# Two fused transformer blocks: the first norm by tokens, layer rows behind the head tile, a plain residual, layers written out on ScalarE and VectorE, PSUM padding and weight splits moved

### What is the reference?

```python
# first block
mod = silu(c) @ w_ada + b_ada                     # 6 x 1024
h = rmsnorm(x, g_pre_mix) * (1 + scale_m) + shift_m
proj = h @ w_in
...
x = x + gate_m * rmsnorm(mixed, g_post_mix)       # the residual
h = rmsnorm(x, g_pre_ffn) * (1 + scale_f) + shift_f
x = x + gate_f * rmsnorm(expert_choice_moe(h), g_post_ffn)
# second block, for l in range(2)
x = x + 0.5 * swiglu(rmsnorm(x, norm_ffn1), w_up, w_down)
x = x + hybrid_mixer(rmsnorm(x, norm_mix), ...)
x = x + 0.5 * swiglu(rmsnorm(x, norm_ffn2), w_up, w_down)
```

### Which lines change?

The sums of squares of the first norm are taken by tokens on ScalarE (a Square with an accumulated sum for each block of 128 tokens), x is scaled before it is transposed, and TensorE makes neither the sums nor the spread row; the gains' vector c gets its Silu behind these. The transposes of the layer rows go behind the head tile. The residual is written in the natural order of features over x; the permuted copy is made later, for the experts' gathers alone, and one group of the transposes goes ahead of those of the affinities. The layer loop is written out on ScalarE and VectorE (TensorE's already was). Of the PSUM banks, the four left empty ahead of the second feed-forward part become two ahead of the down projections of each feed-forward part. Three splits are made earlier.

```diff
         for name, _, w in groups:
-            if name == ("a", 1, 0):
-                at += -sum(self.width) % BANKS
+            if name[0] == "dn" and name[2] == 0:
+                at += -sum(self.width) % BANKS // 2
...
             pe.wait_ge(consts_ready, 1)
-            pe.wait_ge(x_loaded, 16)
-            for c in range(KD):
-                for t in range(TT):
-                    mm = pe.transpose(bank[1 + c // 2][:, S * (c % 2) + P * t:S * (c % 2) + P * (t + 1)],
-                                      x_t[:, t, P * c:P * (c + 1)], ident[:])
-                if c % 2:
-                    mm.then_inc(xT_done, 1)
             pe.wait_ge(rows_loaded, 16 * len(FIRST_ROWS))
             pe.transpose(bank[0][:, 0:n_first], rows_in[0:n_first, 0, :],
                          ident[0:n_first, 0:n_first]).then_inc(colsT_done, 1)
+            for t in range(TT):
+                pe.wait_ge(x_ready, t + 1)
+                for c in range(KD):
+                    mm = pe.transpose(bank[1 + c // 2][:, S * (c % 2) + P * t:S * (c % 2) + P * (t + 1)],
+                                      x_wide_[:, t, P * c:P * (c + 1)], ident[:])
+                    if t == TT - 1 and c % 2:
+                        mm.then_inc(xT_done, 1)
             pe.wait_ge(consts_ready, 2)
-            square_sums(sq_ready, 1, 5, ms_done)
-            spread_columns(rstd_ready, 1, bank[5], TT, rstd_spread)
...
                 if i:
-                    pe.wait_ge(scaled_ready, 1)
                     warm(5)
...
+            head_tile()
             layer_columns()
-            head_tile()
...
-                    mm = pe.transpose(tokens_turned(t)[:, P * k:P * (k + 1)], x_wide_[:, t, P * k:P * (k + 1)], ident[:])
+                    mm = pe.transpose(tokens_turned(t)[:, P * k:P * (k + 1)], x_t[:, t, k::KD], ident[:])
...
+            chunks_out(0)
             for t in range(TT):
                 pe.wait_ge(aff_ready, t + 1)
                 mm = pe.transpose(bank[6][0:E, P * t:P * (t + 1)], aff[:, t, :], ident[:])
             mm.then_inc(affT_done, 1)
-            pe.wait_ge(x_natural, TT)
-            for b in range(4):
+            for b in range(1, 4):
                 chunks_out(b)
...
+            pe.wait_ge(x_permuted, TT)
             def expert(e, j, turn):
...
+            act.activation(table[:], mean_d[:], ACT.Sqrt)
+            act.wait_ge(x_loaded, 16)
+            for t in range(TT):
+                act.activation(x_tok_[:, D * t:D * (t + 1)], x_t[:, t, :], ACT.Square, scale=D ** -0.5,
+                               accum_out=ms_col[:, t:t + 1]).then_inc(squares_done, 1)
+                act.wait_ge(squares_done, t + 1)
+                act.activation(std[:, t:t + 1], ms_col[:, t:t + 1], ACT.Sqrt, bias=EPS).then_inc(std_ready, 1)
             act.wait_ge(cols_ready, 1)
...
-            for b in range(4):
-                act.wait_ge(x_ready, b + 1)
-                act.activation(h[:, 2 * b:2 * b + 2, :], mixin[:, 2 * b:2 * b + 2, :], ACT.Square).then_inc(sq_ready, 1)
-            root(5, 1)
+            for b in (2, 3):
+                act.wait_ge(xT_done, b + 1)
+                act.copy(mixin[:, 2 * b:2 * b + 2, :].rearrange("p c t -> p (c t)"), bank[1 + b]).then_inc(scaled_ready, 1)
...
-            with act.Fori(0, LAYERS) as l:
+            for l in range(LAYERS):
...
                             layer_root(3 * l + (i + 1), i == 2)
+                            split(("upa", f, 1), l)
                         silu(2 * j)
                         silu(2 * j + 1)
-                        split(("upa", f, j + 1) if j < 4 else ("upab", f), l)
+                        if j:
+                            split(("upa", f, j + 1) if j < 4 else ("upab", f), l)
...
                     act.activation(table[:], mean_d[:], ACT.Sqrt)
+                    split(("dn", f, 1), l)
                     u_high(10)
...
+            for t in range(TT):
+                dve.wait_ge(std_ready, t + 1)
+                step(dve.reciprocal(rstd_col[:, t:t + 1], std[:, t:t + 1]))
+                dve.tensor_scalar(x_wide_[:, t, :], x_t[:, t, :], rstd_col[:, t:t + 1], None, ALU.mult).then_inc(x_ready, 1)
...
-            rstd = inverse_root(1, bank[5])
-            dve.wait_ge(x_ready, 4)
-            dve.tensor_tensor(mixin, mixin, rstd.unsqueeze(1).broadcast_to([P, KD, S]), ALU.mult).then_inc(scaled_ready, 1)
...
-                dve.scalar_tensor_tensor(out=x_wide_[:, t, :].rearrange("p (k q) -> p q k", k=KD),
-                                         in0=gated.rearrange("p (q k) -> p q k", k=KD), scalar=rstd,
-                                         in1=x_t[:, t, :].rearrange("p (q k) -> p q k", k=KD), op0=ALU.mult,
+                dve.scalar_tensor_tensor(out=x_t[:, t, :], in0=gated, scalar=rstd, in1=x_t[:, t, :], op0=ALU.mult,
                                          op1=ALU.add).then_inc(x_added, 1)
...
-            with dve.Fori(0, LAYERS) as l:
+            for l in range(LAYERS):
...
-                split(("proj", 4), l, (0,))
+                split(("proj", 4), l)
                 dve.wait_ge(pool_sums, l + 1)
...
-                split(("proj", 4), l, (1,))
```

More of the change, by code:

```diff
@@ L525, in block_kernel @@
             sem("att_pT_ready"), sem("att_done"))
-        mixed_taken, squares_done, x_natural = sem("mixed_taken"), sem("squares_done"), sem("x_natural")
+        mixed_taken, squares_done, x_permuted = sem("mixed_taken"), sem("squares_done"), sem("x_permuted")
         gain_rows_loaded, mixed_gain_ready, mixed_done = (
@@ L922, in head_tile @@
             def head_tile():
-                pe.wait_ge(x_ready, 4)
+                pe.wait_ge(scaled_ready, 4)
                 name = ("win", 3)
@@ L1248, in _ @@
                     expert(turn * TOGETHER + (j + 1), j + 1, turn)
-            square_sums(sq_ready, 5, 0, ms_done)
-            spread_columns(rstd_ready, 2, bank[0], TT, rstd_spread)
+            square_sums(sq_ready, 1, 0, ms_done)
+            spread_columns(rstd_ready, 1, bank[0], TT, rstd_spread)
             def keep_warm(dst, w, n):
@@ L1481, in root @@
                 act.activation(std[:, 0:TT], both_tokens(b), ACT.Sqrt, bias=EPS).then_inc(std_ready, 1)
+            act.wait_ge(consts_ready, 2)
+            act.activation(table[:], mean_d[:], ACT.Sqrt)
[5 more added lines that the diff above has]
+                act.activation(std[:, t:t + 1], ms_col[:, t:t + 1], ACT.Sqrt, bias=EPS).then_inc(std_ready, 1)
             act.wait_ge(cols_ready, 1)
@@ L1516, in _ @@
             act.wait_ge(gains_ready, 1)
-            act.wait_ge(scaled_ready, 1)
+            act.wait_ge(scaled_ready, 4)
             for k in range(KD):
@@ L1621, in _ @@
             att_weights(6)
+            split_first(("wout", 0), (1,))
             evict(11)
-            split_first(("wout", 0), (1,))
             att_copy(5)
@@ L1654, in mixed_root @@
                 squares_of(3 * t + 1, mixed(t)[:, 512:1024], xT_[:, 512:1024])
-                act.wait_ge(squares_done, 3 * t + 2)
+                act.wait_ge(squares_done, TT + 3 * t + 2)
                 act.wait_ge(mixed_taken, 3 * t + 2)
@@ L1662, in x_root @@
                 act.wait_ge(x_added, t + 1)
-                squares_of(3 * t + 2, x_wide_[:, t, :], x_t[:, t, :])
-                act.wait_ge(squares_done, 3 * t + 3)
+                squares_of(3 * t + 2, x_t[:, t, :], x_wide_[:, t, :])
+                act.wait_ge(squares_done, TT + 3 * t + 3)
                 act.activation(std_col[:, 2 * t + 1:2 * t + 2], ms_col[:, 3 * t + 2:3 * t + 3], ACT.Sqrt,
@@ L1688, in _ @@
             for t in range(TT):
-                act.copy(x_t[:, t, :].rearrange("p (q k) -> p q k", k=KD),
-                         x_wide_[:, t, :].rearrange("p (k q) -> p q k", k=KD)).then_inc(x_natural, 1)
+                act.copy(x_wide_[:, t, :].rearrange("p (k q) -> p k q", k=KD),
+                         x_t[:, t, :].rearrange("p (q k) -> p k q", k=KD)).then_inc(x_permuted, 1)
             act.wait_ge(logits_done, 2)
@@ L1731, in _ @@
                 act.activation(h[:, 2 * b:2 * b + 2, :], moe_acc[:, 2 * b:2 * b + 2, :], ACT.Square).then_inc(sq_ready, 1)
-            root(0, 2)
+            root(0, 1)
             def next_input(k, gain, buffer):
@@ L1791, in ffn @@
                         if c + 1 < KD:
-                            split(("dn", f, c + 1), l)
+                            if c:
+                                split(("dn", f, c + 1), l)
                         elif after:
@@ L1921, in _ @@
             relf, relint = rel, reli.bitcast(I32)
+            dve.wait_ge(consts_ready, 1)
+            step(dve.tensor_reduce(first_rows[:], ident[:, 0::32], AX.X, ALU.add))
+            for t in range(TT):
+                dve.wait_ge(std_ready, t + 1)
+                step(dve.reciprocal(rstd_col[:, t:t + 1], std[:, t:t + 1]))
+                dve.tensor_scalar(x_wide_[:, t, :], x_t[:, t, :], rstd_col[:, t:t + 1], None, ALU.mult).then_inc(x_ready, 1)
+                if t == 0:
```

(13 more changed lines are left out.)

### Where does the old version spend its time?

The page is one execution under the profiler, slowest core; times in us unless marked ns, Lnnn a source line. Parts: engine busy times, 40 slices in busy tenths (PEclk is TensorE's granted clock), DMA queues, the critical chain, the costliest instruction groups (busy, mean ns, idle before and its releaser), DMA issues.

```text
span 2289.3 us, 30404 instructions
## 1 busy us (share of the span) xinstructions
PE 1956.7 (85%) x12514; PEld 1402.9 (61%) x12514; DVE 1051.6 (46%) x1247; ACT 688.8 (30%) x771; POOL 35.0 (2%) x25
## 2 busy tenths in 40 slices
PE   7998766676666666766799999999999999999999
PEld 6775222222222222222488899988888889998887
DVE  5753000000000000000387677877768767787776
ACT  3543000000000000000244448453444444845344
POOL 0100000000000000000000002000000000200000
PEclk9997788878888888788899999999999999999999
DMA  8787999999999999999854655555575565555554
GB/s 317 275 303 317 428 428 427 429 428 429 427 430 427 429 427 429 428 429 428 327 184 149 200 175 188 174 188 189 142 223 184 150 200 175 187 175 178 190 152 131
DMA packets 232943, 658.17 MB, mean 288 GB/s; under 512 B 6356, under 2 KB 121476, under 8 KB 208260
## 3 DMA queue, kind: packets, MB, share of 16 engines
q1 hardware_dynamic: 232836, 656.67, 74.9%
HBM read 655.60 MB, written 1.05 MB: 287 GB/s over the span
## 4 chain that ended last, share of the span: by engine, by line
issue 78%; PE 19%; DVE 1%; DMA 1%; POOL 1%; SPq 0%; ACT 0%; DVEq 0%; POOLq 0%; ACTq 0%
PE psum L1291 3%; PE psum L1292 2%; PE psum L1313 2%; PE psum L1314 2%; PE psum L1395 2%; PE psum L1315 2%; PE psum L1396 1%; DVE ring_r L2319 1%; PE psum L966 1%; PE psum L968 1%; PE psum L967 1%; PE psum L853 0%; DMA ring<-in_w_out_dram 0%; PE psum L1362 0%; DMA work<-in_pool_scale_dram 0%
## 5 line engine op out<-in xcount | busy, mean ns | idle before, releaser
L2319 DVE TENSOR_TENSOR ring_r<-ring,ring_r 128x2048 fp32r<-128x2048 f32 (+2 forms) x182 | 452.8, 2519 | 101.0 <-ACT ring_r L1726 100.3
L1291 PE MATMUL psum<-work_r,ring_r 128*128 128x512 f32 x1280 | 452.8, 399 | 5.2 <-DVE ring_r L2319 5.2
L1726 ACT CAST ring_r<-ring 128x2048 fp32r<-128x2048 f32 (+2 forms) x180 | 360.2, 2041 | 286.3 <-PE psum L1396 120.9
L1292 PE MATMUL psum<-work_r,ring_r 128*128 128x256 f32 x1280 | 359.5, 281 | 0.0
L1291 PEld LDWEIGHTS psum<-work_r,ring_r 128*128 128x128 f32 x1280 | 240.5, 188 | 66.2 <-issue 6.3
L1198 PE MATMUL psum<-ring,work 128*32 128x512 f32 x1280 | 193.8, 734 | 96.2 <-DMA ring<-in_w_up_e_dram 70.9
L1313 PE MATMUL psum<-work_r,ring_r 128*128 128x256 f32 x928 | 263.3, 284 | 2.5 <-DVE ring_r L2319 2.5
L1314 PE MATMUL psum<-work_r,ring_r 128*128 128x256 f32 x928 | 262.2, 283 | 0.0
L1315 PE MATMUL psum<-work_r,ring_r 128*128 128x256 f32 x928 | 261.9, 282 | 0.0
L1395 PE MATMUL psum<-work_r,ring_r 128*128 128x512 f32 x704 | 247.3, 396 | 2.7 <-DVE ring_r L2319 2.7
L1292 PEld LDWEIGHTS psum<-work_r,ring_r 128*128 128x128 f32 x1280 | 241.8, 189 | 0.0
(11 more groups left out here) (324 smaller groups left out, 2138.3 us busy)
## 6 DMA issues: line engine op xcount, KB each, us to landing
ring<-in_w_down_e_dram SPq DMA_DIRECT2D x47, 2048.0 KB, 40.4
ring<-in_w_gate_e_dram SPq DMA_DIRECT2D x42, 2048.0 KB, 40.4
ring<-in_ffn_w_up_dram SPq DMA_DIRECT2D x41, 2048.0 KB, 7.9
ring<-in_w_up_e_dram SPq DMA_DIRECT2D x38, 2048.0 KB, 40.5
work<-in_w_up_e_dram SPq DMA_DIRECT2D x26, 2048.0 KB, 40.5
ring<-in_w_in_dram SPq DMA_DIRECT2D x25, 2048.0 KB, 8.0
work<-in_w_gate_e_dram SPq DMA_DIRECT2D x22, 2048.0 KB, 40.8
ring<-in_ffn_w_down_dram SPq DMA_DIRECT2D x32, 1408.0 KB, 7.1
```

The source lines that it names most:

```text
L1291: pe.matmul(dst, w_hi[:, k, cols], h_both(k), start=(k == 0), stop=False)
L1292: mm = pe.matmul(dst[:, 0:S], w_lo[:, k, cols], h_hi_[:, S * k:S * (k + 1)], start=False, stop=(k == KD - 1))
L1726: act.copy(hi_unit(name, unit), raw_unit(name, unit)).then_inc(hi_ready, 1)
L2319: dve.tensor_tensor(lo_unit(name, unit), raw_unit(name, unit), hi_unit(name, unit).bitcast(F32), ALU.subtract).then_inc(lo_ready, 1)
```

### What were the times without the change?

| what | before |
|---|---|
| median of three runs | 2285.84 us (2285.41 to 2285.99) |
| the profiled execution, its own time | 2291.06 us |
| its span in the trace | 2289.3 us |
| TensorE busy over the span | 85% |
| VectorE, ScalarE busy | 46%, 30% |
| start, 0 to 40 us: TensorE busy, DMA share | 29.63 us, 0.96 |
| 80 to 180 us: TensorE busy, DMA share | 99.07 us, 0.80 |
| experts, 400 to 1100 us: TensorE busy, DMA share | 471.20 us, 1.01 |
| layers, 1120 to 1410 us: TensorE busy, DMA share | 284.93 us, 0.57 |
| layers, 1410 to 1700 us: TensorE busy, DMA share | 286.59 us, 0.55 |
| the residual of the second token block (L2235) | 186.38 to 188.38 us |

### Faster or slower?

Change in run time: -1.3%.

| what | before | after |
|---|---|---|
| median of the timed executions | 2285.62 us (2283.47 to 2285.99, 4) | 2256.98 us (2252.20 to 2258.66, 4) |
| ratio to before, 95% interval | | 0.9867 (0.9845 to 0.9889) |
| the profiled execution, its own time; span | 2291.06 us; 2289.3 us | 2257.25 us; 2255.5 us |
| TensorE busy over the span | 85% | 86% |

The kernel became 28.6 us faster by the medians and 30.4 by the ratio; forecast were 17.

A forecast was written before the change was run, and what follows sets the result against it. TensorE was taken to bound the start and the layers, DMA the experts between. Gains of 7 + 1 + 5 + 2 + 2 = 17 us from 2285.8 gave 2269 us, range 2262 to 2277 us.

The forecast's parts named there:

- the sum for the layers: Layers: 5 us from the padding, 2 from the fifth mixer tile's earlier split, 2 from waits in the up projections.
- The start: Ahead of the experts: gains at 31.5 us, not 37.13; 7 of 8.6 us counted, plus 1 for residual and chunk transposes.
- The experts: Between start and layers: bound by DMA, begin when first gate products free slots, so the start's gain is carried through.
- The padding: Layers: second feed-forward part's two 2.7 us waits for the mixer's last bank go with padding ahead of down projections; 5 us.
- The waits for split weights in the up projections: Layers: of 5.2 us, longest 2.4 us at the loop's turn, written-out layers and the earlier split take 2 us.
- The earlier split of the fifth mixer tile: Mixer in the layers: splitting this tile earlier takes most of 2.5 us of waits, counted as 2 us.

### Why was the prediction wrong?

Forecast were 8 us from the start and 9 us from the layers, 17 together, 2269 us. Measured were 28.6 us. The step that failed is the sum for the layers, which was sized at less than half: the layers' part of the change alone took 20.4 us off (13.1 to 27.9), and in the traces their span fell from 1145.4 to 1124.1 us. That is the main cause of the outcome: TensorE, which sets the time of the layers, stood still in 14 places for 15.8 us and now does in 3 for 3.7. The forecast left a row of 2.7 us of these waits out and took the others at their printed length, while each wait costs some 0.25 us more than is printed and the longest ones also a stretch of low clock.

- **The start, forecast at 7 us up to the experts and 1 us around the residual and the router: right.** Products that no longer wait for the first norm began at 11.89 us, from then on the `w_ada` tiles paced them, and the gains came at 31.69 us, forecast 31.5. The head tile began 8.5 us earlier and the tile behind it 7.2 us. The residual in plain order took 1.29 us in place of 2.00. The way from the end of the output projection to the first gather became 1.1 us shorter. With the start's part of the change alone the kernel took 0.9960 of before, 9.2 us less (5.3 to 13.1). The two traces show 12.5 us, but most of the surplus is a fall of TensorE's clock between 140 and 165 us of the trace before (0.86 of full speed), with a wait of 0.93 us. The fall is no property of the old start: another kernel with the old start had 1.00 there, and one with the new start had 0.86 between 140 and 150 us. The experts passed all of it on, as forecast.
- **The padding, forecast at 5 us: the mechanism right, the term too small.** The two waits of 2.7 us ahead of the second feed-forward part were counted bare. With the old padding put back into the changed kernel, 9.4 us came back by the ratios and 8.7 us by the layers' span. Its two waits, 2.3 us each as printed, made the mixer 2.7 us longer; behind them TensorE's clock was at 0.57 and 0.63 of full speed over 4 us, which made the products there 1.8 and 1.7 us longer. So one such wait cost about 4.45 us. The clock fell behind five of the eight such waits, of 2.3 to 2.7 us, that the traces of four kernels hold; in the kernel before it fell behind the second alone. What decides between the two was not found.
- **What the low clock costs a product.** Behind the wait of before at 2090 us a pair of products, of 512 and 256 columns, has its starts 0.43 and 0.21 us apart; at the upper level a pair takes 346.7 or 353.3 ns. The Trainium skill, "TensorE: Matmul & The Clock Gate", in the section "Wait — 56ns, not 53.3ns?", gives from one product's start to the next the columns over 1.2 GHz for the cold array: an estimate of 640 ns for the pair. The trace agrees. For the warm array it gives the columns over 2.4 GHz and about 2.5 ns more, an estimate of 325 ns for the pair. Here the traces differ, and the measurement decides.
- **The waits for split weights in the up projections, forecast at 2 us of 5.2: too small.** Of 5.2 us in four waits, 0.7 us in one is left. Writing the loops out alone, which took VectorE's idle 5.26 us at the loop's turn away, brought the four waits to two of 1.6 us together and the kernel to 0.9979, 4.8 us less (1.1 to 8.5). The forecast saw the wait at the turn but not that each small copy ahead of the split is slower inside the loop, in the first layer too (0.37 us from start to start against 0.24 written out).
- **The down projections, forecast at nothing: missed.** They waited 0.7 us in each of four places for the split of their second tile. The change has ScalarE make that split ahead of the last high half of the products' input, and all four waits went, 2.7 us. Their row stood among the same waits as the rows that were summed.
- **The earlier split of the fifth mixer tile, forecast at 2 us of 2.5: wrong, it gave nothing.** Two waits of 0.83 and 0.44 us in each layer became one of 1.48 us. The forecast read both as waits for the fifth tile; the second was for the sixth, and it was the one that counted. VectorE splits the first low half of the sixth tile while GpSimd multiplies 2560 columns, in 7.63 us before and 7.85 us after, where such a split takes 2.28 us when GpSimd is idle. It ended 7.88 us after GpSimd's start in both, and TensorE began on the sixth tile 58.25 and 58.23 us into the mixer. In one trace, of the changed kernel with one product added to the layers' first feed-forward parts, the two met in the other order in the second layer: the split took 2.28 us, GpSimd's product 7.88 us in place of 5.72, TensorE did not wait there, and the mixer was 1.8 us shorter. So the overlap with GpSimd's product set this wait. The Trainium skill, "SBUF — State Buffer", in its section on the two separate sides, says that VectorE with two operands in SBUF and a GpSimd instruction that reads SBUF hold their shared ports one at a time and the loser is fully blocked; the traces agree, with 5.72 + 2.28 = 8.0 us near the 7.85 and 7.88 seen.
- **The pace of the products, not thought of.** Between the two traces another 4.3 us came from it: the up projections of both second parts took 110.93 us in place of 113.07, without a wait in either kernel. It can't be put down to one line of the change. The kernel with only its layers changed had the quick pace in the same places as the changed kernel, but other places of kernels with other parts of the change had it too; and with one small product more in the changed kernel three of the four feed-forward parts ran at the other pace. The same layers behind the old and the new start differed as well, in four of eight runs of up and down projections. What is shown is that clock, banks and operands do not fix the pace; how much of the 28.6 us in the medians is pace stays open, as a trace exists of one execution of each kernel.

In the two traces the layers' 21.3 us are so 12.1 us of waits, 4.3 us of pace, some 1.7 us of cold clock behind the second padding wait (the first took none in that execution), and 3.2 us more. Most of these are what a wait costs beyond its printed length: down projections that ran at the slow pace in both traces took 63.10 us with a printed wait of 0.67 us and 62.18 without, 0.92 us for 0.67, and the first product behind such a wait has 0.31 us to the next start in place of 0.23. At 0.25 us each, the 11 waits fewer make some 2.7 us, an estimate.

### What carries over to other kernels?

On an engine that sets the time, add up all rows of its waits and put more on each than its length: here a wait printed as 0.67 us cost 0.92, and one printed as 2.3 us cost 4.45 where the clock fell behind it, which it did five times in eight. A hardware loop on an engine that feeds it can cost several microseconds at its turn (5.26 us here); writing the loop out took them away. Where an earlier hand-over is to remove a wait, look at which hand-over comes next and what fixes its time: here the wait moved on to the next tile, whose split stood behind a product of a third engine, and nothing was gained.

### What had not been expected of the hardware

The same stream of products, at full granted clock and without a gap, ran at one of two steady paces, 353.3 or 346.7 ns for a pair of 512 and 256 columns, for stretches of some 50 to 190 us. That is 1.9% of TensorE's time, 2.1 us in each stretch of up projections and 1.2 us in each of down projections. The same products on the same operands and banks ran at either pace in different kernels, with no wait inside them. Whether the pace also differs between executions of one kernel, and so makes part of their spread of several microseconds, is not shown, as each kernel has one trace. What holds the pace was not found.
